# Down products of a mixture-of-experts layer: two output blocks in turns over the gated blocks

## The edit

`down_rows` no longer finishes half `q = 0` before `q = 1`: for each gated block `k` it makes the matmul of both halves, so both end with the last block. `down` does the same for its first two output blocks over the gated blocks 0 to 6; then it waits for block 7, and finishes block `d = 0` and block `d = 1` with one matmul each. Blocks 2 to 7 are as before.

```diff
                 for q in range(2):
                     pe.wait_ge(S("w_in0", 4 + q), 16 * r + 16)
                     pe.wait_ge(S("tr_bank", q), tiles_to(r) + 1)
-                    for k in range(KT):
-                        if q == 0:
-                            pe.wait_ge(S("hT"), 8 * r + k + 1)
+                for k in range(KT):
+                    pe.wait_ge(S("hT"), 8 * r + k + 1)
+                    for q in range(2):
                         last = t_.matmul(bank(6 + q), hT[:, k, 0:P], wslot[4 + q][:, k, :], start=(k == 0), stop=(k == KT - 1))
-                    last.then_inc(S("yt_ps", q), 1)
+                        if k == KT - 1:
+                            last.then_inc(S("yt_ps", q), 1)
 
             def down(b, n, before, wide):
                 for d in range(8):
                     g, c = 4 + d // 4, (d % 4) * P
                     if d % 4 == 0:
                         pe.wait_ge(S("w_in0", g), 16 * b + 16)
-                    if d < 2:
-                        pe.wait_ge(S("tr_bank", d), before + 1)
-                    else:
+                    if d == 0:
+                        for h in range(2):
+                            pe.wait_ge(S("tr_bank", h), before + 1)
+                        for k in range(KT - 1):
+                            pe.wait_ge(S("hT"), 8 * b + k + 1)
+                            for h in range(2):
+                                t_.matmul(bank(6 + h)[:, 0:n], wslot[4][:, k, P * h:P * (h + 1)], hT[:, k, 0:n],
+                                          start=(k == 0), stop=False)
+                        pe.wait_ge(S("hT"), 8 * b + KT)
+                    if d >= 2:
                         pe.wait_ge(S("yv"), 8 * wide + d - 1)
-                    for k in range(KT):
-                        if d == 0:
-                            pe.wait_ge(S("hT"), 8 * b + k + 1)
+                    for k in range(KT - 1 if d < 2 else 0, KT):
                         last = t_.matmul(bank(6 + d % 2)[:, 0:n], wslot[g][:, k, c:c + P], hT[:, k, 0:n],
                                          start=(k == 0), stop=(k == KT - 1))
                     last.then_inc(S("down", d % 2), 1)
```

## What the kernel has to compute

```python
def expert_block(args):
    xb, e = args
    gu = xb @ w_gu[e] + b_gu[e]                    # 1024 -> 2 x 1024
    gate, up = jnp.split(gu, 2, axis=-1)
    gate = jnp.minimum(gate, SWIGLU_LIMIT)
    up = jnp.clip(up, -SWIGLU_LIMIT, SWIGLU_LIMIT)
    return ((up + 1.0) * (gate * jax.nn.sigmoid(SWIGLU_ALPHA * gate))) @ w_down[e] + b_down[e]

y = lax.map(expert_block, (xin, block_e)).reshape(p, d)
out = jnp.zeros((t + 1, d), y.dtype).at[buf_tok].add(y * buf_gate[:, None].astype(y.dtype))
```

## Baseline

| what | value |
|---|---|
| time, median of 3 runs | 2278.12 us (2277.05 to 2282.48) |
| the profiled execution, its own time | 2280.22 us |
| its span in the profile | 2278.6 us |
| TensorE matmuls busy | 2182.4 us, 96% of the span |
| VectorE, ScalarE, GpSimd busy | 749.6, 366.7, 577.8 us |
| gate and up matmuls (L1832) | 973.6 us in 12,544 records |
| matmuls of wide down products (L1860) | 273.4 us in 1,920 records |
| matmuls of narrow down products (L1845) | 236.4 us in 544 records |
| granted TensorE clock, mean | 0.972 of full speed |
| memory traffic, mean | 222 GB/s |

### Profiler output for the unedited kernel

How to read it: one execution, slowest core, us unless ns; L and a number is a source line. 1 busy time by engine, 2 the same in 40 slices (tenths; PEclk the granted TensorE clock), 3 DMA queues, 4 the chain that set the end, 5 groups by cost and what they waited for, 6 DMA issues and landing times.

```text
span 2278.6 us, 48350 instructions
## 1 busy us (share of the span) xinstructions
PE 2182.4 (96%) x20312; PEld 1799.5 (79%) x20313; DVE 749.6 (33%) x1810; ACT 366.7 (16%) x864; POOL 577.8 (25%) x828
## 2 busy tenths in 40 slices
PE   8999996998896999999999999999999999999997
PEld 5665444676565989898998989889898898998975
DVE  2233776454632172222222222222222222212224
ACT  2222653233221101010100101001010010110101
POOL 1123222212423122223222222222232222322222
PEclk9999997988997999999999999999999999999999
DMA  7000024011017788988889799998999979899897
GB/s 266 1 0 19 19 37 155 20 47 48 29 38 242 264 272 276 292 260 280 288 278 319 231 339 297 291 322 286 305 304 297 328 243 337 271 345 353 265 325 290
DMA packets 381988, 505.99 MB, mean 222 GB/s; under 512 B 19248, under 2 KB 295284, under 8 KB 381720
## 3 DMA queue, kind: packets, MB, share of 16 engines
q1 hardware_dynamic: 362632, 459.58, 60.1%
q0 software_dynamic: 19136, 43.29, 7.0%
HBM read 472.19 MB, written 33.05 MB: 222 GB/s over the span
## 4 chain that ended last, share of the span: by engine, by line
PE 75%; DVE 3%; issue 3%; POOL 1%; DMA 1%; DVEq 0%; POOLq 0%; ACT 0%; SPq 0%; ACTq 0%
PE ps L1832 40%; PE ps L1860 12%; PE ps L1845 10%; PE ps L1259 5%; PE ps L1810 2%; PE ps L1819 1%; PE ps L1110 1%; DVE arena L1371 1%; PE ps L1061 1%; PE ps L1068 1%; DVE arena L1358 1%; PE ps L1104 0%; POOL arena L1671 0%; PE ps L1217 0%; DVE arena L2048 0%
## 5 line engine op out<-in xcount | busy, mean ns | idle before, releaser
L1832 PEld LDWEIGHTS ps<-arena 128*64 128x64 f32 (+1 forms) x12544 | 961.3, 152 | 19.5 <-issue 17.3
L1832 PE MATMUL ps<-arena 128*64 128x108 f32 (+29 forms) x12544 | 973.6, 273 | 2.0 <-issue 1.0
L2002 DVE TENSOR_SCALAR arena<-ps,arena 128x108 f32<-128x108 f32 (+29 forms) x256 | 92.4, 361 | 1065.7 <-PE ps L1832 1062.1
L1668 POOL TENSOR_TENSOR arena<-arena 128x108 f32<-128x108 f32 (+29 forms) x256 | 133.1, 520 | 1070.9 <-DVEq L2009 1070.9
L1860 PE MATMUL ps<-arena 128*128 128x224 f32 (+14 forms) x1920 | 273.4, 303 | 0.2 <-POOL arena L1671 0.2
L1744 ACT ACTIVATE arena<-arena 128x108 f32<-128x108 f32 (+29 forms) x256 | 81.4, 318 | 1180.8 <-DVE arena L2002 1180.8
L1860 PEld LDWEIGHTS ps<-arena 128*128 128x128 f32 x1920 | 270.4, 189 | 1.0 <-POOL arena L1671 0.5
L1845 PE MATMUL ps<-arena 128*128 128x512 f32 x544 | 236.4, 592 | 0.0
L1845 PEld LDWEIGHTS ps<-arena 128*128 128x128 f32 x544 | 102.0, 190 | 122.1 <-issue 121.7
L550 PE MATMUL ps<-arena 128*128 128x384 f32 (+1 forms) x512 | 171.4, 494 | 2.1 <-DVE arena L653 2.1
L550 PEld LDWEIGHTS ps<-arena 128*128 128x128 f32 x512 | 97.5, 193 | 68.1 <-DVE arena L653 2.4
(11 more groups left out here) (283 smaller groups left out, 1533.3 us busy)
## 6 DMA issues: line engine op xcount, KB each, us to landing
arena<-in_exp_w_gu SPq DMA_DIRECT2D x256, 1024.0 KB, 10.7
arena<-in_exp_w_down SPq DMA_DIRECT2D x64, 2048.0 KB, 11.1
arena<-in_exp_b_down SPq DMA_DIRECT2D x17, 512.0 KB, 10.5
arena<-in_x SPq DMA_DIRECT2D x16, 512.0 KB, 9.3
arena<-in_w_in SPq DMA_DIRECT2D x8, 1024.0 KB, 9.5
h_dram<-arena SPq DMA_DIRECT2D x16, 512.0 KB, 2.8
arena<-in_w_out SPq DMA_DIRECT2D x1, 4096.0 KB, 14.1
arena<-h_dram SPq DMA_DIRECT2D x8, 512.0 KB, 13.4
```

What stands on the lines that cost most here:

```text
L1668: v.tensor_tensor(gmn[m % 2][:, 0:n], gmn[m % 2][:, 0:n], umn[m % 2][:, 0:n], ALU.mult).then_inc(S("gum", m % 2), 1)
L1832: last = t_.matmul(bank(m % 4)[c0:c1, q * CAP:q * CAP + n], wslot[g][:, k, 256 * q + c + c0:256 * q + c + c1], xT[:, k, 0:n], start=(k == ...
L2002: v.tensor_scalar(gmn[r][:, 0:n], bank(m % 4)[:, 0:n], of[:, m:m + 1], LIMIT, ALU.add, ALU.min).then_inc(S("gmn", r), 1)
```

## Expected

TensorE was taken to bound the expert stage. Bank wait 7.4 us plus tail 0.5 less gain 1.5 made 6.4 us more, so 2284.5 us, 8 times in 10 between 2279 and 2290.

## Measured

The edit hardly moved the run time (+0.26%).

| | before | after |
|---|---|---|
| median of 33 runs, us | 2277.63 (2272.57 to 2282.48) | 2283.55 (2278.80 to 2286.85) |
| ratio to before | | 1.0026, 95% interval 1.0021 to 1.0031 |
| the profiled execution, its own time, us | 2280.22 | 2280.25 |
| its span, us | 2278.6 | 2278.6 |

The account below looks back on a forecast made before the run.

Parts of the forecast that it names:

- TensorE is the bound, and only its waits inside a down product count: Expert stage: the chain runs through TensorE expert after expert, so only time it waits inside a down product counts.
- A new bank wait of 0.47 us at 196 columns and 0.5 us at 132, 7.4 us in all: Wide down products: block 2 waits for block 0's eviction, only one matmul between; 7.4 us over 15 experts.
- A gain of 1.5 us from asking later for the last gated block: Down products: late wide experts wait perhaps 0.1 to 0.2 us for the last gated block; whole gain 1.5 us.
- The case for a faster kernel: Wide products: 0.3 us excess is all waiting, eviction wait hides; 15 times 0.4 us, 2272 us; over 0.3% faster: 0.08.
- The narrow products gain nothing: Narrow down products: the wait for the last gated block comes after 6 us and is nothing now.
- The later release of 2 MB of weights: Second down weights: first slot released 7 us later, but their 2 MB have a whole gate product to land.
- 0.5 us more in the tail: Last narrow expert: both halves end together, so VectorE does both after the end, 0.5 us more.

## Afterwards

### Why the prediction was right, and which of its terms were off

The cause of the slower kernel (2283.55 us against 2277.63, ratio 1.0026) is a new wait in each of the 15 wide down products. Output block 2 reuses the PSUM bank of block 0 and waits for ScalarE to evict it. Before the change all eight matmuls of block 1 lay between the end of block 0 and block 2 (2.65 us at 196 columns); with both blocks in turns up to the last gated block, one matmul does (0.33 us). A product of 196 columns went from 21.23 to 21.74 us, one of 132 columns from 14.59 to 14.97. The cause is shown by experiment: with turns over only four gated blocks, so that four matmuls lie between, the products took 21.22 and 14.40 us and the kernel 2274.96 us; with block 0 ended last, so that none does, they took 22.08 and 15.20 us and the kernel 2287.19 us.

- **TensorE is the bound, and only its waits inside a down product count: held.** The 15 wide products grew by 6.7 us in all: by 0.42 to 0.53 us each at 224 to 140 columns, 0.05 us at 136 and 0.38 us at 132. The 33 runs put the whole cost at 5.9 us, with an interval of 4.8 to 7.1 us. In the traces the stretch from the first wide product on grew by 5.6 us, as the rest of it was 1.1 us shorter in the later trace: 2.05 us shorter behind the first wide expert (mostly idle issue of TensorE, 2.24 us against 0.48), 0.5 us longer behind the second and behind the fifth. The narrow products that lie in these pieces took 13.73 us in both traces. Over six traces the time between the first and the last wide product, without the wide products, was between 1093.4 and 1095.9 us (1095.5 before, 1094.5 after, 1095.3 with the wide products alone changed), so this difference is that of two executions.
- **A new bank wait of 0.47 us at 196 columns and 0.5 us at 132, 7.4 us in all: right in kind, 0.7 us too low.** By the sums of the wide products the changed kernel loses 8.1 us against the one with four gated blocks in turns, 0.43 us at 224 columns rising to 0.57 us at 132. The prediction counted 0.32 us from the end of a matmul's slot (the start of the next matmul's record) to its reader, 0.43 us of eviction and 0.05 us to restart, less one matmul of 0.33 us. In the trace of after, ScalarE starts 0.26 us after the slot of block 0 ends (981.80 to 982.07 us); the 0.32 us had been read from VectorE. The eviction took 0.43 us, and 0.05 us later block 2 started. The 0.05 us had no row behind it, and held as far as the start of the next record. What was left out is that this record is 0.10 us longer than the others, with its weight load no longer ahead of it. That makes 0.41 + 0.10 = 0.51 us at 196 columns, where 0.47 was forecast.
- **A gain of 1.5 us from asking later for the last gated block: held, at 1.35 us.** The kernel with four gated blocks in turns shows it without the bank wait: nothing at 224 to 176 columns, 0.01 us at 168, rising to 0.15 at 140, then 0.52 us at 136 and 0.19 us at 132. The prediction put 0.1 to 0.2 us on the late wide experts and had not seen the wait at 136 columns, where TensorE of before stood idle until GpSimd had written the last gated block. That is over a third of the gain, so the closeness of the sum is in part luck. The case for a faster kernel had each wide product lose 0.4 us of waiting and the eviction wait hidden; that much waiting was there in one product of 15, and the eviction wait was not hidden: TensorE stood idle for 4.0 us in it, in all 15 products.
- **The narrow products gain nothing: held.** They take 13.73 us before and after, and the narrow part of the change alone ran in 2276.10 us, ratio 1.0000 (0.9989 to 1.0011). The last gated block is written at the latest 1.44 us after a narrow product starts, and even the old order asked for it only after 6 us. The later release of 2 MB of weights, for which the prediction counted on a whole gate product, cost nothing that this run shows.
- **0.5 us more in the tail: wrong, it was nothing.** The step took VectorE to be free when the last product ends. It is scaling other rows until 2268.4 us, some four microseconds after TensorE ended, before the change and after it.

The sum was 6.4 us and 2284.5 us; measured were 5.9 us and 2283.55 us (half of the difference in time is the start of the forecast, 2278.12 us by three runs where 33 give 2277.63). Two terms that were too high (the tail by 0.5 us, the gain by 0.15) met one that was 0.7 us too low (the bank wait). That they cancel is luck.

The Trainium skill, in "TensorE: Matmul & The Clock Gate", section "Step-by-step: what each phase is for", says that TensorE pulls a weight load ahead of the matmuls in flight, when it meets none of their row groups or goes to the background weight buffer, so that the next weights load while the current matmul runs. The traces agree: at a steady pace a record takes 0.166 us at 196 columns although a weight load takes 0.19 us. Where the wait for the eviction held the load back too (7.8 us of idle weight loading against 4.0 us of idle matmuls, over 15 products), the first record behind it took 0.43 us instead of 0.33.

### What to carry to other kernels

When two accumulations take turns so that a late operand is asked for later, both banks come free at the end together: count the matmuls between the last one into a bank and the first that reuses it, and compare their time with the eviction plus the restart, not with the eviction alone. Stop taking turns as soon as the late operand is safe; here, by the sums of the wide products, four of eight blocks gave the whole gain of 1.35 us, and seven cost 8.1 us more. Before that, look at the last operand's landing against the time at which it is asked for: a wait that isn't there in the five widest products, is under 0.2 us in all but one of the others and 0.5 us in that one, isn't worth a new dependence.

### What the runs showed that was not expected

- A stall of TensorE costs more than its idle time, and here by the same amount whatever its length: 0.25 us at 196 columns, counted from record end to record start. 96 records took 16.19 us after a stall of 0.24 us and also after one of 0.56 us (with block 0 ended last), where the steady pace gives 15.94. So 0.24 us idle brought 0.51 us of longer product, and the 0.32 us more of idle time brought 0.34 us more.
- One wide product of 15 behaved unlike its neighbours before the change: that of 136 columns lost 0.52 us on the last gated block, those of 140 and 132 columns 0.15 and 0.19. The trace with the narrow products alone changed, in which the wide ones are those of before, shows the same. Why this block is written later against the start of its product is open. A term read from a few products and interpolated over the widths misses it.
- Taking turns between two PSUM banks at each matmul is free in float32: 13.73 us for 16 matmuls of 512 columns in both orders, and 0.166 us per record at 196 columns in turns and out of turns.
- The stages ahead of the experts vary between executions: the first wide down product started at 757.38, 761.58, 761.88, 764.49, 765.39 and 767.46 us in the six traces. A difference of 0.26% can't be read from the spans of two profiles. Even the stretch behind differs by up to 2.5 us without the wide products. The wide products themselves repeat: they sum to 272.55 us in both traces in which they are as before, and to 279.25 us in both in which they are changed alike.
